# Transposing by DMA instead of on TensorE in an eight-core decoder-trunk kernel: x, x2, keys, heads' output and x3

## The chip, the cores and the metric

The kernel runs on the 8 cores of one Trainium2 chip. Each core works on its own share of the batch, and the cores exchange nothing. The metric is device microseconds of the slowest core; lower is better.

## What is computed

One layer of a hybrid decoder trunk, cut here to what the change touches. D_MODEL is 1024; each core has 2048 prompt tokens (one sequence) and 64 sample tokens (16 sequences of 4).

```python
xn = rmsnorm(h, norm_mix)
q, fg, iv, og, ca, cg = split(xn @ w_in, 6)                # six blocks of 512 columns
forget = lb + (1 - lb) * sigmoid(fg)
o, s_new = hgrn2_scan(silu(q), 1 - forget, iv, log(forget), s0)   # 4 heads, 128x128 state each
o_a = rmsnorm(o, hgrn_out_norm) * silu(og)                 # per head
z = depthwise_conv31(ca * sigmoid(cg)) + bias
o_b = silu(layernorm(z) * gain + bias)
h = h + concat(o_a, o_b) @ w_out
xn2 = rmsnorm(h, norm_ffn)
h = h + (silu(xn2 @ w_gate) * (xn2 @ w_up)) @ w_down
gate = sigmoid(rmsnorm(h, norm_ple) @ w_ple_gate)
h = h + gate * (p @ w_ple_proj)
y = rmsnorm(h, norm_final)
```

The outputs are y and the new recurrent and convolution states, for prompt and samples.

## The kernel before, in words

The order of the work is written out by hand, one program for each engine (`sync`, `pool`, `pe`, `act`, `dve`), tied together by semaphores: `N(name, ...)` raises one, `W(name, ...)` is waited for. The program is built twice, so that a wait may name a signal that comes later in the text. TensorE's eight PSUM banks are six for matmuls (`pg`, handed out in turn by `Banks.take`; a bank's next user waits until its last content has been read) and two for transposes (`pt`).

Tokens come in 17 tiles: 0 to 15 are 128 prompt tokens each, 16 is the 64 sample tokens. Tokens lie on partitions when a tile is loaded (x) or when `out_proj` leaves it (x2, the first residual sum). Matmuls contract over partitions, so the normalised tile is turned first: eight 128x128 transposes on TensorE into PSUM (`transposes`, L711 to L718), which VectorE copies to SBUF, multiplied by the norm weight of each feature (`turned`, L1682).

**Stage one** works in four groups g of four tiles. For a group, PE runs `in_chunk` for the blocks f, q, v, og, cg, ca (four chunks of eight matmuls each), two `k_turn` (16 transposes of the keys, copied out by ScalarE's `k_out`), four `scores`, four `updates` (which read the turned keys in `ks`), three `out_proj` of the group before, four `out_tile`, `conv`, and four `cat_turn` (four transposes each of the heads' output `ctok`, copied and scaled into `cat` by VectorE's `cat_out`). The x tiles of the next group are turned between these (`transposes(4 * g + 4, "xT", ...)` and so on). The first chunk of block f waits for the last x tile of its group. x2 tiles 0 to 7 are turned into `x2st`, stored to DRAM (`store_x2`) and loaded back into `xn2T[0]` and `xn2T[1]` once the input weights under them have been used (`load_x2`); tiles 8 to 15 go straight to `xn2T[2]` and `xn2T[3]`. `xtok` is a pair of buffers that all x and x2 tiles go through, in the order of the list `XTOK`; whoever writes it waits for the transposes of two tiles before.

In group 0 VectorE's order is: two `scores_out`, `x_norm(4)`, `conv_in(0, 0)`, `x_norm(5)`, `scores_out(0, 2)`, `conv_in(0, 1)`, `scores_out(0, 3)`, then `state_step` 0 to 3 with `x_turned(4)` and `x_turned(5)` among them, `conv_in(0, 2)`, `conv_in(0, 3)`, `x_turned(6)`, `x_turned(7)`. ScalarE normalises x tiles 6 and 7 and all x2 tiles (`to_xtok`).

**Stage two**, `unit`, is the feed-forward gate and up projection, from about 320 us, with the sample tokens' work among its first 28 units. **Stage three**, from 675 us, is for each tile i: `down(i, 0)` (22 matmuls), `gates(i - 2)` (20 matmuls), `down(i, 1)`, and `turn3(i - 1)`, eight transposes of x3; ScalarE squares and scales x3 (`h2_norm`), VectorE copies the turned x3 out (`x3_turned`, L2135). After the loop the sample tokens' sums and tile 15 follow.

**SyncE's queue** issues most DMAs in a fixed order, and a wait in it holds all that stand behind. Before the group loop: `load_x(4)`, `load_x(5)`, a wait for the weights of block ca, `load_x(6)`, `load_x(7)`. In a group: `store_u` and `load_u4` (the convolution's input goes through DRAM to be shifted), x loads, `store_h` and `load_h` of the residual, `store_x2`, `load_x2` at the end of group 2. POOL issues the weight loads and computes the reciprocal roots (`rstd`).

## Time and profile before

| | |
|---|---|
| median of 3 timed runs | 928.11 us |
| lowest and highest of them | 927.27 and 1047.93 us |
| the profiled execution | 925.66 us |
| span of its slowest core (core 5), first to last instruction | 924.0 us |
| spans of the 8 cores | 920.2 to 924.0 us |
| PE busy | 886.1 us (96%) |
| DVE, ACT, POOL busy | 436.1, 383.1, 163.1 us |
| granted TensorE clock, mean | 0.993 |

A busy time is the sum of an engine's instructions; matmuls overlap in the pipeline, so that a mean duration times a count is more than the time that they take. Line numbers (L717) are those of the kernel before. An arrow in a row, as in `[0.89 <-ACT z L1246]`, tells how long the engine was idle ahead of the instruction and what ended the idle time.

### The profile page before, as it was taken

The page shows a single profiled execution, that of the slowest core. Times are in us where ns is not written, and L with a number is a line of the kernel's source. Part 1 is how long each engine was busy: PE and PEld are TensorE (multiplying, and loading weights), DVE is VectorE, ACT ScalarE, POOL GpSimd, SP SyncE. Part 2 cuts the span into 40 slices and gives each one's busy share as a digit, 9 for nine tenths or more (in the row PEclk, how much of TensorE's full clock was granted, in tenths as well). Part 3 has the DMA queues.
Part 4 walks back from the last instruction along what each step waited for, and adds up shares of the span by engine and source line. Part 5 has one row for each costly group of instructions (what it writes and reads, how often), then busy time and mean ns, then how long its engine had stood idle before and what let it go on. Part 6 is the DMA issues. An engine that isn't in the chain of part 4 may idle for free.

```text
span 924.0 us, 17029 instructions; the slowest of 8 cores (920.2 to 924.0 us)
## 1 busy us (share of the span) xinstructions
PE 886.1 (96%) x5791; PEld 460.4 (50%) x5791; DVE 436.1 (47%) x670; ACT 383.1 (41%) x679; POOL 163.1 (18%) x289
## 2 busy tenths in 40 slices
PE   3999999999999999999999999999999999999995
PEld 2454455445455544444764645646454444444463
DVE  3375587487566754597322211212213444444445
ACT  2674766685475556545321211111123333333323
POOL 6413103101300311232110000100011122121112
PEclk9998999999999999999999999999999999999998
DMA  9966637506667683953099860410641232332311
GB/s 184 157 158 143 108 70 227 163 13 167 184 79 167 167 225 101 192 149 92 13 146 168 120 92 1 63 30 1 91 103 32 68 97 71 75 95 52 97 61 58
DMA packets 70124, 98.81 MB, mean 107 GB/s; under 512 B 4363, under 2 KB 53131, under 8 KB 70025
## 3 DMA queue, kind: packets, MB, share of 16 engines
q1 hardware_dynamic: 40409, 68.33, 26.6%
q0 software_dynamic: 29632, 29.40, 23.1%
q8 instruction: 50, 0.82, 0.4%
q14 instruction: 33, 0.27, 0.1%
HBM read 100.83 MB, written 27.13 MB: 138 GB/s over the span
## 4 chain that ended last, share of the span: by engine, by line
PE 80%; DVE 7%; issue 5%; ACT 4%; DMA 2%; POOL 1%; DVEq 0%; ACTq 0%; SPq 0%; POOLq 0%
PE pg L879 31%; PE pg L1161 16%; PE pg L735 10%; PE pg L1187 6%; PE pg L852 4%; PE pg L767 3%; PE pg L1195 1%; PE pt L717 1%; DMA hist<-sc 1%; DVE L L1757 1%; PE pg L733 1%; PE pt L1178 1%; DMA hst<-xp 1%; ACT V L1246 1%; ACT L L1247 1%
## 5 line engine op out<-in xcount | busy, mean ns | idle before, releaser
L879 PE MATMUL pg<-xn2T,slot 128*128 128x512 bf16 (+1 forms) x1600 | 289.3, 342 | 0.0
L879 PEld LDWEIGHTS pg<-xn2T,slot 128*128 128x128 bf16 x1600 | 155.3, 98 | 128.9 <-issue 3.8
L1991 DVE TENSOR_TENSOR hid<-hid,pg 128x512 bf16<-128x512 bf16 (+1 forms) x110 | 65.3, 594 | 207.7 <-PE pg L879 202.2
L1161 PE MATMUL pg<-wdn,hid 128*128 128x512 bf16 x704 | 156.7, 379 | 0.0
L1246 ACT ACTIVATE hid<-pg 128x512 bf16<-128x512 f32 (+1 forms) x110 | 57.3, 521 | 220.9 <-PE pg L879 220.9
L1161 PEld LDWEIGHTS pg<-wdn,hid 128*128 128x128 bf16 x704 | 68.3, 98 | 79.3
L520 POOL TENSOR_SCALAR ss<-ss 128x1 f32<-128x1 f32 (+1 forms) x65 | 23.8, 366 | 376.1 <-ACT junk L1246 195.3
L735 PE MATMUL pg<-xnT_odd,win 128*128 128x512 bf16 x256 | 60.6, 392 | 2.6 <-DVE xnT_odd L1682 1.6
L2128 DVE TENSOR_TENSOR hd<-hd,pg 128x512 f32<-128x512 f32 x32 | 22.0, 688 | 82.3 <-PE pg L1161 82.3
L735 PE MATMUL pg<-xnT_even,win 128*128 128x512 bf16 x256 | 59.1, 388 | 1.9 <-DVE xnT_even L1682 1.5
L1187 PE MATMUL pg<-wpgs,xn3T 128*128 128x512 bf16 x256 | 60.5, 379 | 0.0
L852 PE MATMUL pg<-wout,cat 128*128 128x512 bf16 x256 | 56.4, 379 | 0.0
L2144 DVE TENSOR_TENSOR yb<-yb,pg 128x512 f32<-128x512 f32 x32 | 21.9, 687 | 44.4 <-ACT yb L1246 44.4
L735 PEld LDWEIGHTS pg<-xnT_odd,win 128*128 128x128 bf16 x256 | 24.9, 100 | 34.7 <-issue 9.1
L735 PEld LDWEIGHTS pg<-xnT_even,win 128*128 128x128 bf16 x256 | 25.0, 100 | 33.1 <-issue 5.9
L1246 ACT ACTIVATE yb<-pg 128x512 f32<-128x512 f32 x33 | 19.6, 596 | 50.7 <-PE pg L1187 48.3
L1187 PEld LDWEIGHTS pg<-wpgs,xn3T 128*128 128x128 bf16 x256 | 24.8, 98 | 29.6
L852 PEld LDWEIGHTS pg<-wout,cat 128*128 128x128 bf16 x256 | 24.8, 98 | 28.9
L522 POOL TENSOR_TENSOR ss<-ss,mhalf 128x1 f32<-128x1 f32 (+1 forms) x65 | 36.7, 564 | 10.0 <-POOL ss L520 0.8
L1246 ACT ACTIVATE xn<-hd 128x1024 bf16<-128x1024 f32 x16 | 16.9, 1057 | 46.9 <-DVE hd L2128 46.9
L717 PE MATMUL pt<-ident_b,xtok 128*128 128x128 bf16 (+1 forms) x264 | 20.7, 229 | 14.0 <-DVE xtok L1841 12.9
L1246 ACT ACTIVATE ybj<-hd 128x1024 bf16<-128x1024 f32 x16 | 16.9, 1056 | 36.1 <-DVE hd L2150 32.6
(254 smaller groups left out, 1118.7 us busy)
## 6 DMA issues: line engine op xcount, KB each, us to landing
u<-uds SPq DMA_DIRECT2D x64, 135.0 KB, 3.5
hst<-xp SPq DMA_DIRECT2D x16, 512.0 KB, 7.2
h1s<-hst SPq DMA_DIRECT2D x16, 512.0 KB, 3.8
hd<-h1s SPq DMA_DIRECT2D x16, 512.0 KB, 5.7
yp<-yb SPq DMA_DIRECT2D x15, 512.0 KB, 3.8
xst<-xp SPq DMA_DIRECT2D x11, 512.0 KB, 6.7
win<-w_in POOLq DMA_DIRECT2D x5, 1024.0 KB, 24.6
slot<-wg POOLq DMA_DIRECT2D x5, 1024.0 KB, 13.1
```

The costliest lines, as they stand in the source:

```text
L520: e.tensor_scalar(out=ss[:r, n, i:i + 1], in0=ss[:r, n, i:i + 1], scalar1=1.0 / D, scalar2=EPS, op0=ALU.mult, op1=ALU.add).then_inc(*N("ms ...
L522: e.tensor_tensor(out=ss[:r, n, i:i + 1], in0=ss[:r, n, i:i + 1], in1=mhalf[:r, 0:1], op=ALU.pow).then_inc(*N("rs%d" % n, i))
L717: ins = e.transpose(out=pk[:, k * r:(k + 1) * r], in_=xtok[:r, at_, k * 128:(k + 1) * 128], identity=ident_b[:r, :r])
L735: ins = e.matmul(bk[:], lhsT=w[:, k, 128 * n:128 * n + 128], rhs=xnT_of(g)[:, k, :], start=(k == 0), stop=(k == 7))
L767: ins = e.matmul(bk[32 * b:32 * b + 32, :], lhsT=diag[:, c, 8 * b + m, :], rhs=u4[:, c % 2, b, 4 * m:4 * m + 512], start=(m == 0), stop=(m ...
L852: ins = e.matmul(bk[:], lhsT=lhs, rhs=wout[:, half, k, :], start=(k == 0), stop=(k == 7))
L879: ins = e.matmul(bk[:, :cn], lhsT=w[:, k, 128 * n:128 * n + 128], rhs=xn2T[min(col, 3)][:, k, c0 - 512 * min(col, 3):c0 - 512 * min(col, 3 ...
L1161: ins = e.matmul(bk[:], lhsT=hid[:, k, tok(i)], rhs=wd[:, k, 512 * half:512 * half + 512], start=(k == 0), stop=(k == 21))
L1187: ins = e.matmul(bk[:], lhsT=xn3T[:, i % 2, k, :], rhs=wpg[:, half, k, :], start=(k == 0), stop=(k == 7))
L1246: return e.activation(out=out, in_=in_, func=func, scale=scale, **more)
L1991: e.tensor_tensor(out=h_, in0=h_, in1=B.at(("ff", k_, 1))[:, :cn], op=ALU.mult).then_inc(*N("hid", k_))
L2128: e.tensor_tensor(out=hd[i % 4][:r, sl], in0=hd[i % 4][:r, sl], in1=B.at(("dn", i, half))[:r, :], op=ALU.add).then_inc(*N("h2", i, half))
```

## The change

Twelve x tiles (4 to 15), sixteen x2 tiles (0 to 15), the keys of all four groups, the heads' output of all four groups and fifteen x3 tiles (0 to 14) are turned by `dma_start_transpose`, issued by SyncE, which writes the turned tile into SBUF where the matmuls read it. TensorE's transposes of them go, and so do the copies out of PSUM. x tiles 0 to 3 and 16, and x3 of tile 15, are still turned on TensorE.

A norm weight can't be applied in a copy any more. So three weights are loaded as rows spread over all partitions (`gmix`, `gffn`, `gple`), and one VectorE instruction multiplies a token-major tile by the reciprocal root of each token and by the weight of each feature. x2 and x3 are scaled by VectorE in place of ScalarE, x tiles 6 and 7 too. `cat_out` becomes a scaling in place in SBUF, and moves to the next group. x2 tiles 0 to 7 are stored token-major, and turned on their way back from DRAM. At the end three instructions move.

```diff
     def sync(e):
...
+        def turn_x(i):
+            k = XTOK_AT[("xT", i)]
+            e.wait_ge(*W("xn1", i))
+            if i >= 8:
+                e.wait_ge(*W("in_ps", i // 4 - 2, "ca", 3))
+            e.dma_start_transpose(out=xnT_of(i // 4)[:, :, 128 * (i % 4):128 * (i % 4) + 128], in_=xtok[:, k % 2, :]).then_inc(*Dm("xtok_out%d" % (k % 2), "xT", i))
+        def out_x2(i):
+            k = XTOK_AT[("x2T", i)]
+            e.wait_ge(*W("xn2", i))
+            if i < 8:
+                e.dma_start(out=x2s[tok(i), :], in_=xtok[:, k % 2, :]).then_inc(*Dm("xtok_out%d" % (k % 2), "x2T", i))
+                return
+            g = i // 4
+            e.wait_ge(*W("inS_ps", "cg" if g == 2 else "ca"))
+            e.dma_start_transpose(out=xn2T[g][:, :, 128 * (i % 4):128 * (i % 4) + 128], in_=xtok[:, k % 2, :]).then_inc(*Dm("xtok_out%d" % (k % 2), "x2T", i))
+        def turn_k(g):
+            e.wait_ge(*W("nk", g, 3))
+            for h in H4:
+                e.dma_start_transpose(out=ks[:, h, 0, :].rearrange("p (c t) -> p c t", t=128), in_=qk[:, h, 1, :]).then_inc(*Dm("kt_in%d" % (h // 2), g, h))
+        def turn_cat(g, cs):
+            for c in cs:
+                e.wait_ge(*W("ctok", g, c, 3))
...
+                e.dma_start_transpose(out=cat[:, :, 0, 128 * c:128 * c + 128], in_=ctok[:, c, :]).then_inc(*Dm("ct_in", g, c))
         def load_x2(g, name):
             e.wait_ge(*W("inS_ps", name))
...
+            for i in range(4 * g, 4 * g + 4):
+                k = XTOK_AT[("x2T", i)]
+                e.wait_ge(*W("xtok_out%d" % (k % 2), "x2T", i))
+                e.dma_start_transpose(out=xn2T[g][:, :, 128 * (i % 4):128 * (i % 4) + 128], in_=x2s[tok(i), :]).then_inc(*Dm("x2_in%d" % g, i))
         e.wait_ge(*W("w_ca"))
         load_x(6)
         load_x(7)
+        e.wait_ge(*W("consts_all"))
+        for gain, row in ((gmix, nmix), (gffn, nffn)):
+            e.dma_start(out=gain[:], in_=row.partition_broadcast(128)).then_inc(*Dm("g_in"))
         for g in range(NG):
+            turn_k(g)
+            if g == 0:
+                turn_x(4)
+                turn_x(5)
+            elif g < 3:
+                turn_x(4 * g + 6)
+                turn_x(4 * g + 7)
             store_u(g, 0)
             store_u(g, 1)
             load_u4(g, 0)
...
+            if g == 0:
+                turn_x(6)
             store_u(g, 2)
             load_u4(g, 1)
             store_u(g, 3)
             if g == 0:
+                turn_x(7)
                 load_x(8)
                 load_x(9)
                 load_u4(g, 2)
                 load_u4(g, 3)
+                turn_cat(0, range(4))
                 load_x(10)
                 load_x(11)
+                turn_x(8)
+                turn_x(9)
                 continue
...
             load_h(i0 + 3)
+            out_x2(i0)
             load_u4(g, 2)
+            out_x2(i0 + 1)
             store_h(i0 + 3)
             load_u4(g, 3)
-            if g < 3:
-                store_x2(g - 1, 0)
+            turn_cat(g, range(2))
+            out_x2(i0 + 2)
+            turn_cat(g, (2, 3))
+            out_x2(i0 + 3)
...
+        def turn_x3(i):
+            e.wait_ge(*W("xn3", i))
+            if i >= 2:
+                e.wait_ge(*W("pg_ps", i - 2, 1))
+            e.dma_start_transpose(out=xn3T[:, i % 2, :, :], in_=xn3[i % 2][:]).then_inc(*Dm("x_in%d" % (i % 2), "x3", i))
...
             if i + 4 < NT:
                 load_hd(i + 4)
+            if i + 2 < 15:
+                turn_x3(i + 2)
     def pe(e):
...
         turns_and_scores(0)
         in_chunk(0, "ca", 0)
         in_chunk(0, "ca", 1)
+        in_chunk(0, "ca", 2)
+        in_chunk(0, "ca", 3)
         for c in range(4):
             updates(0, c)
-        transposes(4, "xT", "xnT")
-        transposes(5, "xT", "xnT")
-        in_chunk(0, "ca", 2)
-        in_chunk(0, "ca", 3)
-        transposes(6, "xT", "xnT")
         for c in range(4):
             out_tile(0, c)
-        transposes(7, "xT", "xnT")
         in_chunk(1, "f", 0)
...
             down(i, 1)
-            if i:
-                turn3(i - 1)
     def act(e):
...
+            gate(15, (0,))
             sq_S(3)
-            gate(15, (0,))
     def dve(e):
...
+        def h_norm(i):
+            k = XTOK_AT[("x2T", i)]
+            e.wait_ge(*W("rs1", i))
...
+            e.wait_ge(*xtok_free(k))
+            e.scalar_tensor_tensor(out=xtok[:, k % 2, :], in0=hst[:, i % 3, :], scalar=ss[:, 1, i:i + 1], in1=gffn[:], op0=ALU.mult, op1=ALU.mult).then_inc(*N("xn2", i))
         def cat_out(g, c):
-            e.wait_ge(*W("ct_ps", 4 * g + c))
...
+            e.wait_ge(*W("ct_in", g, 3))
+            sl = cat[:, :, 0, 128 * c:128 * c + 128]
+            e.tensor_scalar(out=sl, in0=sl, scalar1=vec[:, 32:33], scalar2=None, op0=ALU.mult, op1=ALU.bypass).then_inc(*N("cat", g, c))
         def x_norm(i):
...
+            if 4 <= i < 16:
+                if i == 4:
+                    e.wait_ge(*W("g_in"))
+                e.scalar_tensor_tensor(out=xtok[:, k % 2, :], in0=x_home(i), scalar=ss[:, 0, i:i + 1], in1=gmix[:], op0=ALU.mult, op1=ALU.mult).then_inc(*N("xn1_v", i))
...
             gains(g)
             if g:
+                for c in range(4):
+                    cat_out(g - 1, c)
                 z_scaled(g - 1, 0)
                 z_scaled(g - 1, 1)
-                if g < 3:
-                    x_turned(4 * g + 4)
...
                 state_step(0, 2)
-                x_turned(4)
+                x_norm(6)
                 state_step(0, 3)
-                x_turned(5)
                 conv_in(0, 2)
                 conv_in(0, 3)
-                x_turned(6)
-                x_turned(7)
+                x_norm(7)
...
         for i in range(15):
+            if i:
+                h2_norm(i - 1)
             h2(i, 0)
...
-        out_y(14)
-        gain_S(3)
         for half in range(2):
...
             if half == 0:
...
+                gain_S(3)
...
         mean_S(3)
+        out_y(14)
```

`xtok_free(k)` is the wait for the DMA (for x tiles 0 to 3 and 16: for TensorE's transposes) that last read the buffer. ScalarE's `k_out`, `x_norm` and `h_norm` go, and so does its scaling in `h2_norm`; VectorE's new `h2_norm(i)` scales x3 with `gple` in one instruction.

## Rows read from the trace of the kernel before

**Rows 1.** The page, its first part: busy time, share and instructions

```profile
PE 886.1 (96%) x5791; PEld 460.4 (50%) x5791; DVE 436.1 (47%) x670; ACT 383.1 (41%) x679; POOL 163.1 (18%) x289
```

**Rows 2.** Stretches: us, PE, PEld, DVE, ACT, POOL busy, clock, DMA share, GB/s

```profile
74.00:78.00 4.00, 3.50 (x9) 1.30 (x10) 2.81 (x8) 1.19 (x2) 2.42 (x4) 0.50 0.90 200
...
450.00:675.40 225.40, 225.40 (x1329) 129.91 (x1328) 47.85 (x84) 42.36 (x84) 12.18 (x14) 1.00 0.50 73
```

**Rows 3.** Groups of instructions: TensorE's transposes, all forms

```profile
L717 PE MATMUL pt<-ident_b,xtok 128*128 128x128 bf16 (+1 forms) x264 | 20.7, 229 | 14.0 <-DVE xtok L1841 12.9 <-ACT ks L1246 0.6 <-ACT xtok L1246 0.4
...
L1178 PE MATMUL pt<-ident_b,xn 128*128 128x128 bf16 x128 | 9.8, 219 | 0.0
...
L827 PE MATMUL pt<-ident_b,ctok 128*128 128x128 bf16 x64 | 5.4, 219 | 2.0 <-DVE cat L1813 1.9
...
L777 PE MATMUL pt<-ident_b,qk 128*128 128x128 bf16 x64 | 4.5, 219 | 0.6 <-DVE xnT_odd L1682 0.3 <-DVE xnT_even L1682 0.3
```

**Rows 4.** The chain that ended last: start, us, what (stage three, and group 1)

```profile
131.56 0.89 PE pt L717 x16
...
703.92 4.75 PE pg L1161 x22
709.12 4.75 PE pg L1161 x22
```

**Rows 5.** Timeline, group 0: start, us, engine, instruction, idle ahead of it

```profile
56.44 0.80 SPq L329 DMA_DIRECT2D xst_b<-xp  x2
...
58.54 0.76 DVE L1841 TENSOR_SCALAR xtok<-xst,ss 128x1024 bf16<-128x1024 f32 x1 [0.39 <-POOL ss L522]
...
61.30 1.06 ACT L1246 ACTIVATE junk<-xst_b 128x1024 bf16<-128x1024 f32 x1 [0.93 <-DMA xst_b<-xp]
...
62.60 1.06 ACT L1246 ACTIVATE junk<-xst_b 128x1024 bf16<-128x1024 f32 x1 [0.15 <-DMA xst_b<-xp]
...
67.60 0.68 DVE L1790 TENSOR_TENSOR Yg<-Y,gm 128x512 f32<-128x512 f32 x1
...
71.31 2.53 SPq L365 DMA_DIRECT2D u<-uds  x4
...
74.50 6.43 PE L735 MATMUL pg<-xnT_odd,win 128*128 128x512 bf16 x16 [1.58 <-DVE xnT_odd L1682]
```

**Rows 6.** DMA issues: KB each, median us from issue to landing

```profile
u<-uds SPq DMA_DIRECT2D x64, 135.0 KB, 3.5
...
xn2T<-x2s SPq DMA_DIRECT2D x4, 512.0 KB, 11.4
...
gfin<-nfin SPq DMA_DIRECT2D x1, 512.0 KB, 4.4
```

**Rows 7.** Groups of instructions: VectorE's scaling with a weight row, its copies

```profile
L2158 DVE SCALAR_TENSOR_TENSOR yb<-hd,ss,gfin 128x1024 f32<-128x1024 f32 x15 | 19.1, 1277 | 0.9 <-POOL ss L522 0.9
...
L1682 DVE TENSOR_TENSOR xnT_even<-pt,vec 128x1024 bf16<-128x1024 bf16 x8 | 9.7, 1218 | 0.1
...
L1813 DVE TENSOR_SCALAR cat<-pt,vec 128x512 bf16<-128x512 bf16 x16 | 7.0, 479 | 6.7 <-PE pt L827 6.7
```

**Rows 8.** Timeline, group 1

```profile
120.00 0.68 DVE L1771 SCALAR_TENSOR_TENSOR qk<-t,L 128x512 bf16<-128x512 f32 x1
...
125.53 0.81 ACT L1247 ACTIVATE cat<-z,vec 128x512 bf16<-128x512 f32 x1 [0.56 <-DVE z L1829]
...
127.08 0.87 PE L785 MATMUL pg<-qk 128*128 128x128 bf16 x8 [0.89 <-ACT z L1246]
...
135.75 1.06 PE L796 MATMUL pg<-V,ks 128*128 128x128 bf16 x16
```

**Rows 9.** Timeline, group 3: PE's sample block og, and its first updates

```profile
276.34 1.10 PE L750 MATMUL pg<-xnS,win 128*128 128x64 bf16 x32
...
295.91 1.16 PE L796 MATMUL pg<-V,ks 128*128 128x128 bf16 x8
```

**Rows 10.** Timeline, the end: VectorE's last output row of tile 14

```profile
911.96 1.28 DVE L2158 SCALAR_TENSOR_TENSOR yb<-hd,ss,gfin 128x1024 f32<-128x1024 f32 x1 [0.92 <-POOL ss L522]
```

More of the change, by code:

```diff
@@ L1044, in pe @@
         conv(0, 2)
-        for c in range(4):
-            cat_turn(0, c)
         in_chunk(1, "q", 2)
@@ L1099, in pe @@
             in_chunk(g + 1, "f", 3)
-            transposes(i0 + 3, "x2T", "x2st")
             conv(g, 3)
-            for c in range(4):
-                cat_turn(g, c)
             in_chunk(g + 1, "q", 0)
@@ L1936, in dve @@
                 x_norm(9)
-                for c in range(4):
-                    cat_out(0, c)
                 continue
@@ L1974, in dve @@
                 break
-            x2_turned(i0 + 2)
-            x2_turned(i0 + 3)
-            for c in range(4):
-                cat_out(g, c)
+            h_norm(i0 + 3)
             if g == 1:
```

226 lines of the change are left out of this document (79 added, 147 removed).

## The prediction

> **What bounds the kernel now.** I read the page first: PE is busy for 886.1 of 924.0 us, DVE for 47%, ACT for 41% [rows 1]. The stretches come next: from 450.00 to 675.40 PE is busy for 225.40 of 225.40 us at full clock [rows 2]. So nearly every microsecond of PE's work is a microsecond of the time, and PE's instructions are the first thing to count. The timelines at the seams of stage one then tell where PE stands still and for whom: there a wait decides, and PE work that is taken out ahead of a wait saves nothing.
>
> **What PE loses.** Transposes are 264 + 64 + 64 + 128 [rows 3], of which 40 for x tiles 0 to 3 and 16 and 8 for x3 of tile 15 stay: 472 go, or 59 packs of eight. The mean of 219 to 229 ns is a latency, since transposes overlap in the pipeline. What a pack takes from the path is read in stage three: `down(i, 1)` starts at 703.92 and lasts 4.75, the next matmuls start at 709.12, and only eight transposes lie between [rows 4]: 709.12 - 708.67 = 0.45 us. Sixteen in group 1 take 0.89 [rows 4]. I take 0.446 us for a pack: 59 x 0.446 = 26.3 us. At that, all of it on the path, the profiled execution would be 925.7 - 26.3 = 899.4. Three places change this sum.
>
> **Group 0, up to block f of group 1.** This is where I expect the change to lose. SyncE issues `load_x(6)` and `load_x(7)` at 56.44 to 57.24 [rows 5], as it must wait for block ca's weights ahead of them. Behind them now stand the loads of `gmix` and `gffn`, 512 KB each, then the keys' four turns. VectorE's `x_norm(4)` waits for both loads, and behind it in VectorE's order stand `conv_in(0, 0)`, `x_norm(5)`, `scores_out(0, 2)` and all that frees PE's banks for `updates`. Before, `x_norm(4)` began at 58.54 [rows 5]. x tiles 6 and 7 were there at about 61.30 and 62.60 by their squares on ACT [rows 5], so one load of this size follows another by 1.3 us: the two rows land at 62.6 + 2 x 1.3 = 65.2. The low end is 62.4 (a row of this kind alone took 4.4 us [rows 6], from 58.0), the high end 69.4 (11.4 us, the slowest row of 512 KB [rows 6]). From `x_norm(4)` to the end of `x_norm(7)` VectorE has four scalings at 1.28 us [rows 7] (5.1), six others of 512 columns (four `conv_in`, two `scores_out`) at 0.68 to 0.69 with hardly a gap (4.1), and four state steps, one of one and three of two such instructions with 0.1 between (5.6): 14.8 us, so 80.0. SyncE can't turn tile 7 at once: `store_u(0, 2)`, `load_u4(0, 1)` (2.53 us of issues [rows 5]) and `store_u(0, 3)` stand ahead, which ends near 80.9. The trace has no DMA transpose. I take for one tile the 3.5 us of the nearest row, a shifted load of 135 KB issued in fours [rows 6], with 2 and 5.7 (half of 11.4) as ends. So block f of group 1 starts near 84.5 and not at 74.50 [rows 5]: +10 us. The low end is +3 (no wait for the rows at all: 58.5 + 14.8 + 0.9 + 3.5 = 77.7), the high end +16 (69.4 + 14.8 + 0.9 + 5.7 = 90.8). The six packs that go in this stage are in this difference already. PE comes cold out of the pause, but it does so now as well: in 74 to 78 us its granted clock is 0.50 of 2.4 GHz, the lower level [rows 2], behind an idle time of 1.58 us [rows 5] and shorter ones before. I add nothing for it.
>
> **The keys and the first half of groups 1 and 2.** The keys must be in `ks` when `updates` begin. In group 1 the last key is ready at 120.68, `updates` began at 135.75 [rows 8] and will begin some 3 us earlier: 12 us for four transfers of 128 KB, whose four issues and one landing of 3.5 us fit. In group 0 SyncE reaches the keys at 58 us only, but there `updates` wait for banks until after 69 us anyway, by the sum above. Up to the third `scores`, however, PE is not the bound in these groups: it stood still for 0.89 us for a bank that ACT had to free [rows 8], and ACT had come from `ln_out` after 0.56 us of waiting for VectorE's scaled z [rows 8]. Four packs lie ahead of that point in each of the two groups (two x tiles, the keys). Without them PE waits longer and begins at most 0.56 us earlier, as on VectorE two copies of 1.22 us go but four `cat_out` come (0.48 us each from PSUM [rows 7], less from SBUF perhaps). I take 0.3 us a group: 8 packs (3.6 us) give 0.6.
>
> **The rest of stage one, and stage two's start.** 59 - 6 - 8 = 45 packs are left, the 15 of x3 among them: 45 x 0.446 = 20.1 us, as PE is dense around them. PE's wait of 1.9 us for the copy out of `cat` goes too [rows 3], of which I take 1.5. VectorE loses 28 copies of 1.22 us and wins 43 scalings of 1.28, of which 15 replace ACT's in stage three and its 15 copies of the same length; in stage one its work is nearly the same and ACT's falls, so neither becomes a bound there. x tiles 8 to 15 are turned at least half a group ahead of their use by the order of the queue. x2 of tiles 8 to 15 is needed by unit 8 and unit 24, so its price is nothing; if a turn took 10 us it would still be. In group 3 the queue is fuller: the turns of x2 tiles 4 to 7 wait for the sample block og, at 277.4 us, the keys' turns stand behind them, and `updates` began at 295.91 [rows 9], so 18.5 us, less one for packs gone and one landing of 2 to 3: 1.5 MB in 15 us. That holds above 100 GB/s. In this stretch I put 0.
>
> The Trainium skill speaks on the speed of such a transfer with two voices. "VectorE: DVE Perf Modes", section "The three transpose paths", gives 390 ns to a 128x128 on TensorE and 1309 ns by DMA; "Advanced Engine Details and Errata", section "X-Bar Transpose (TRN2)", says that on trn2 they are as fast as ordinary DMAs. The first price in series would be an estimated 10.5 us for a tile and 21 us for a group's keys, and would turn this change into a loss; TensorE's own price in this trace, 0.056 us in a stream, is far under that page's, so I take its figures as those of one lone operation.
>
> **Stage three and the end.** The 15 packs of x3 are counted. A turned x3 has to be there for `gates`, three blocks of 4.75 us [rows 4] and one of gates after `down(i, 1)`, over 14 us; the scaling of 1.28 us [rows 7], the small steps ahead of it and the transfer need about 8 by my estimate. If that cover were gone, each late microsecond would count 15 times. At the end VectorE wrote tile 14's row (1.28 us at 911.96 [rows 10]) and a gain (0.69) ahead of tile 15's gates. Behind the change the first stands after them, and tile 15's sigmoid goes ahead of a square on ACT. The gain of 0.69 moves behind half of that work and stays. I take 1.5 us, from 0 to 2.
>
> **Sum.** -20.1 - 0.6 - 1.5 - 1.5 + 10 = -13.7. The profiled execution of 925.66 us becomes 912.0. It lies 2.4 us under the median of 928.11, so a median is forecast at **914 us**. The likeliest case's own range is 906 to 921 (group 0 at +3 to +16). About 2% is what a measurement of this kernel can tell from no change: 909.5 and 946.7 are the borders.
>
> **Rivals.** (a) Group 0 costs little or nothing. For it speaks that a weight row alone landed in 4.4 us [rows 6], so the two may come quickly, and that a delay there may be taken up again by ACT and VectorE, which are not full. Against it: PE bounds what follows, and a bound engine takes nothing up. With +3 in place of +10 the median is 907; with 0, 904. With all 59 packs on the path and waits gone as well it is 925.7 - 26.3 - 3.0 + 2.4 = 899. (b) Slower than before: DMA transposes are slow, and the keys of group 3 come late behind x2 tiles 4 to 7 in SyncE's queue. At the rate of the slowest row of 512 KB (11.4 us, 45 GB/s) the 1.5 MB take 34 us, 19 more than there are; group 0 pays 2 more, which gives 914 + 21 = 935. It passes the time before from 50 GB/s downward (1.5 MB in 30 us, 15 late). For it speaks that no row here shows such a transfer; against it, that even shifted loads of 135 KB land in 3.5 us. (c) The turns are fast but hold SyncE's queue, so that `load_u4` for the last two convolutions of a group comes late. Their four issues alone take 2.53 us [rows 5]; at 2 us late in each of four groups that is 8 us and 922. (d) The change moves nothing, as PE waits for the same chains of ACT and VectorE in every group: against it stand 225 full us in stage two and stage three without a single wait of PE there. I give it no chance of its own.
>
> **Chances.** Forecast and its own range 0.50, with (c) 0.57; (a) 0.33; (b) 0.10. Faster by over 2%, 0.35: nearly all of (a) and the lower edge of the forecast. Within 2%, 0.58. Slower by over 2%, 0.07, most of (b), at rates under that of the row. The range that should hold 8 in 10 is 901 to 930.
>
> **What would show it.** After the change: no transposes of tiles on PE but 48 (and those of the samples' keys and states); the gap of 0.45 us gone behind every `down(i, 1)` in stage three; `x_norm(4)` at about 65 us with a wait for a DMA of `gffn`, and PE's block f of group 1 at 84 us; a wait of 2 to 3 us ahead of the third `scores` in groups 1 and 2; no wait for keys. I'm wrong if PE waits for `ks`, `cat` or `xn3T`, if block f of group 1 starts before 78 us, or if a tile of stage three gets shorter by anything but 0.45 us.

## The result, and the profile after

The changed kernel is slower. It took 944.69 us (the profiled run) and 940.42 us, the kernel before 925.92 to 928.11; the ratio is 1.0167, with a 95% interval from 1.0105 to 1.0228. Runs in which the cores of one die had a lower clock and were slower for it, two of the four here, are left out in all that follows. The sign is thus sure, and whether it passes 2% isn't. The forecast was 914 us, with 901 to 930 as the range, so the result lies outside it, in the other direction. The span went from 924.0 to 943.0 us.

PE has the work that it was to have. The first part of the page of the changed kernel:

```profile
PE 869.1 (92%) x5319; PEld 436.0 (46%) x5319; DVE 433.8 (46%) x661; ACT 339.3 (36%) x637; POOL 164.0 (17%) x289
```

It is the answer to [rows 1]: 472 instructions fewer and 17.0 us less busy, but 92% of a longer span. (The 59 packs were 26.3 us of the path; busy time fell by less, and the mean granted clock fell from 0.993 to 0.970, so that a part of what stayed ran slower.) The groups of transposes, against [rows 3]:

```profile
L795 PE MATMUL pt<-ident_b,xtok 128*128 128x128 bf16 (+1 forms) x40 | 4.4, 283 | 12.5 <-DVE xtok L1831 12.5
L1216 PE MATMUL pt<-ident_b,xn 128*128 128x128 bf16 x8 | 0.6, 219 | 0.0
```

The 48 that were to stay are there, and no others of tiles. So the change does what it says, and time went to waits. PE's waits, what it waited for, us in total, times and the longest:

```profile
PE pt L795 <- DVE xtok L1831: 12.5, 4, 10.1
PE pg L988 <- DMA hist<-sc: 12.3, 1, 12.3
PE pg L869 <- DVE scm L1762: 7.4, 2, 6.8
PE pg L848 <- DVE hst L1726: 6.7, 3, 2.9
PE pg L881 <- DVE u L1734: 5.3, 1, 5.3
PE pg L857 <- ACT z L1281: 3.7, 2, 1.8
PE pg L969 <- POOL dgS L648: 3.4, 1, 3.4
PE pg L816 <- DMA xnT_odd<-xtok: 2.9, 1, 2.9
...
PE pg L869 <- DMA ks<-qk: 2.2, 2, 1.8
```

The first and the seventh were there before, and so were 1.8 of the 3.7 us for `z`. The largest new one is in no term of the prediction: 12.3 us for `hist`, the convolution history of the samples, which the change doesn't touch. It comes in four tiles of 240 KB, which SyncE loads and PE turns, one ahead of each of units 8 to 11 of stage two; below they are the history tiles 0 to 3, or the first to the fourth.

To see where the time went, the same six events of PE are read from the records of every core, and their median over the eight cores taken, in us from the span's start. This evens out the cores of the changed kernel, whose spans lie between 931.2 and 943.0 us.

| kernel | block f of group 1 | norm sums of group 0 | history tile 0 | history tile 2 | first `down` | end |
|---|---|---|---|---|---|---|
| before | 75.1 | 99.6 | 371.9 | 381.6 | 674.5 | 923.0 |
| changed | 85.8 | 109.7 | 373.9 | 399.4 | 694.4 | 935.3 |
| difference | +10.7 | +10.1 | +2.0 | +17.7 | +19.9 | +12.3 |

Four steps can be read off: group 0 costs 10.7; groups 1 to 3 give back 8.7, where 15.5 were forecast; between the first history tile and stage three 17.9 are lost, where nothing was forecast; stage three and the end give 7.6, where 8.2 were forecast. Together these are the +12.3 of the last column; forecast were -13.7, and the 26.0 us between the two are 17.9 of the history's stretch, 6.8 of groups 1 to 3, 0.7 of group 0 and 0.6 of the end.

**Group 0.** The timeline of the changed kernel, VectorE, TensorE and SyncE:

```profile
57.72 8.29 SPq L393 DMA_TRANSPOSE ks<-qk  x4
...
76.18 1.23 SPq L354 DMA_TRANSPOSE xnT_odd<-xtok  x1
...
66.26 1.28 DVE L1828 SCALAR_TENSOR_TENSOR xtok<-xst,ss,gmix 128x1024 bf16<-128x1024 f32 x1 [8.88 <-DMA gffn<-nffn]
...
78.61 1.28 DVE L1828 SCALAR_TENSOR_TENSOR xtok<-xst_b,ss,gmix 128x1024 bf16<-128x1024 f32 x1
...
85.23 6.55 PE L816 MATMUL pg<-xnT_odd,win 128*128 128x512 bf16 x16 [2.85 <-DMA xnT_odd<-xtok]
```

Against [rows 5], `x_norm(4)` starts at 66.26 and not at 58.54, after 8.88 us of waiting for the rows of gains; the last normalisation ends at 79.89, and f starts at 85.23 (forecast: 65.2, 80.0 and 84.5). The clock of 84 to 88 us is 0.50, as in [rows 2], so 1.2 GHz:

```profile
84.00:88.00 4.00, 2.77 (x7) 1.04 (x8) 3.38 (x12) 0.00 (x0) 2.40 (x4) 0.50 0.84 279
```

**Groups 1 to 3.** Rows of the changed kernel's timeline in group 1, SyncE, VectorE and TensorE, which stand beside [rows 8] in time:

```profile
148.93 6.88 SPq L346 DMA_DIRECT2D h1s<-hst  x3
156.69 0.33 SPq L342 DMA_DIRECT2D hst<-xp  x1
...
155.33 1.28 DVE L1691 SCALAR_TENSOR_TENSOR xtok<-hst,ss,gffn 128x1024 bf16<-128x1024 f32 x1
...
164.21 1.29 DVE L1726 TENSOR_TENSOR hst<-hst,pg 128x512 f32<-128x512 f32 x2 [1.29 <-DMA hst<-xp]
...
165.15 2.53 PE L848 MATMUL pg<-u,diag 128*32 128x512 bf16 x32 [2.89 <-DVE hst L1726]
```

The reload of the buffer of h waits for its normalisation, which now is VectorE's and stands behind three residuals. So it is issued at 156.69; the kernel before issued it earlier:

```profile
149.27 0.33 SPq L335 DMA_DIRECT2D hst<-xp  x1
```

The fourth residual waits for that reload, and `conv(1, 1)` for a bank that the residual frees: 2.89 us. Ahead of the third scores PE waits 1.83 us for z in group 1 (0.89 in [rows 8]), foreseen as 2 to 3.

**From the first history tile to the last.** SyncE, GpSimd and TensorE of the changed kernel:

```profile
379.49 0.38 SPq L346 DMA_DIRECT2D h1s<-hst  x1
380.03 3.70 SPq L365 DMA_TRANSPOSE xn2T<-xtok  x2
383.83 0.72 SPq L346 DMA_DIRECT2D h1s<-hst  x1
386.22 10.61 SPq L365 DMA_TRANSPOSE xn2T<-xtok  x2
396.93 2.76 SPq L513 DMA_DIRECT2D shp<-Y  x4
399.78 0.93 SPq L495 DMA_DIRECT2D hist<-sc  x2
...
382.47 0.98 POOL L639 DMA_DIRECT2D slot<-wg  x1
383.45 0.88 POOL L639 DMA_DIRECT2D slot<-wu  x1
...
406.41 1.03 PE L988 MATMUL pg<-ident_f,hist 120*128 120x120 f32 x4 [12.29 <-DMA hist<-sc]
```

and of the kernel before:

```profile
373.49 5.49 SPq L435 DMA_DIRECT2D hist<-sc  x2
...
369.48 0.98 POOL L561 DMA_DIRECT2D slot<-wg  x1
...
386.67 0.60 PE L920 MATMUL pg<-ident_f,hist 120*128 120x120 f32 x4 [0.17 <-DMA hist<-sc]
```

Before, SyncE reached the third and fourth history load at 373.49. Now the four turns of x2 tiles 12 to 15 stand ahead of them in its queue. The row of 10.61 us is the last two: 3.84 us of issuing at 386.22, a wait until 392.05 for VectorE's normalisation of tile 15, which had itself waited until 390.65 for the turn of tile 13 to empty its buffer, and 4.66 us of issuing at 392.17. 2 MB of weights had been issued at 382.47 to 384.33. The loads go out at 399.78, land 6.5 us later, and PE stands still until 406.41. (The core shown is the slowest, 7.3 us behind that of the kernel before at history tile 0 already. On the median of the cores the third load goes out at 392.5, and at 372.6 before.) In that stretch (380 to 417 us) PE is busy for 22.2 of 37 us, and the granted clock is 0.77 of 2.4 GHz on the average, after a stretch at full clock:

```profile
380.00:417.00 37.00, 22.21 (x103) 10.04 (x101) 10.27 (x16) 12.28 (x25) 6.70 (x8) 0.77 1.00 198
```

So the wait itself is 12.3 of the 17.9 us. Behind it PE worked from 406.4 to 412 at a granted clock of 0.50, the lower level, which costs another 2.8 us (an estimate: half of the 5.6 us).

**Stage three.** A row of the chain of the changed kernel, against [rows 4]:

```profile
730.45 9.50 PE pg L1199 x44
```

44 matmuls without a gap, where 0.45 us for the transposes lay between two blocks of 22. That was right to the digit.

### The profile page after: what moved, and what is told of

It reads as the page before. It is cut to its first block, busy times and chain, and to the rows that moved or that the text cites. A ratio compares the mean times of both kernels' runs of the same rounds, so it can differ in the third digit from the quotient of the medians.

```text
span 943.0 us, 16017 instructions; the slowest of 8 cores (931.2 to 943.0 us)
## 1 busy us (share of the span) xinstructions
PE 869.1 (92%) x5319; PEld 436.0 (46%) x5319; DVE 433.8 (46%) x661; ACT 339.3 (36%) x637; POOL 164.0 (17%) x289
## 4 chain that ended last, share of the span: by engine, by line
PE 70%; DMA 12%; DVE 5%; issue 5%; SPq 4%; ACT 1%; POOL 1%; DVEq 0%; ACTq 0%; POOLq 0%
PE pg L947 28%; PE pg L1199 16%; PE pg L816 6%; PE pg L1225 5%; PE pg L918 4%; DMA win<-w_in 4%; PE pg L848 3%; PE pg L814 2%; SPq L411 2%; DMA slot<-wu 2%; DMA hst<-xp 2%; PE pg L1233 1%; DMA gffn<-nffn 1%; DMA xn2T<-xtok 1%; DMA hist<-sc 1%
## 5 line engine op out<-in xcount | busy, mean ns | idle before, releaser
L947 PE MATMUL pg<-xn2T,slot 128*128 128x512 bf16 (+1 forms) x1600 | 293.3, 345 | 0.3 <-DMA slot<-wu 0.3
L947 PEld LDWEIGHTS pg<-xn2T,slot 128*128 128x128 bf16 x1600 | 156.4, 99 | 133.3 <-issue 10.1
L1970 DVE TENSOR_TENSOR hid<-hid,pg 128x512 bf16<-128x512 bf16 (+1 forms) x110 | 65.2, 593 | 216.4 <-PE pg L947 212.7
L1199 PE MATMUL pg<-wdn,hid 128*128 128x512 bf16 x704 | 154.4, 379 | 0.0
L598 POOL TENSOR_SCALAR ss<-ss 128x1 f32<-128x1 f32 (+1 forms) x65 | 18.0, 276 | 374.5 <-ACT junk L1281 190.8
L600 POOL TENSOR_TENSOR ss<-ss,mhalf 128x1 f32<-128x1 f32 (+1 forms) x65 | 39.2, 603 | 9.9 <-POOL ss L598 0.4
L848 PE MATMUL pg<-u,diag 128*32 128x512 bf16 x512 | 31.9, 392 | 6.8 <-DVE hst L1726 6.7
L2117 DVE SCALAR_TENSOR_TENSOR xn<-hd,ss,gple 128x1024 bf16<-128x1024 f32 x16 | 20.6, 1285 | 25.8 <-POOL ss L600 25.8
## 6 DMA issues: line engine op xcount, KB each, us to landing
slot<-wg POOLq DMA_DIRECT2D x5, 1024.0 KB, 12.6
```

The source lines that it names most:

```text
L600: e.tensor_tensor(out=ss[:r, n, i:i + 1], in0=ss[:r, n, i:i + 1], in1=mhalf[:r, 0:1], op=ALU.pow).then_inc(*N("rs%d" % n, i))
L848: ins = e.matmul(bk[32 * b:32 * b + 32, :], lhsT=diag[:, c, 8 * b + m, :], rhs=u4[:, c % 2, b, 4 * m:4 * m + 512], start=(m == 0), stop=(m ...
L947: ins = e.matmul(bk[:, :cn], lhsT=w[:, k, 128 * n:128 * n + 128], rhs=xn2T[min(col, 3)][:, k, c0 - 512 * min(col, 3):c0 - 512 * min(col, 3 ...
L1199: ins = e.matmul(bk[:], lhsT=hid[:, k, tok(i)], rhs=wd[:, k, 512 * half:512 * half + 512], start=(k == 0), stop=(k == 21))
L1970: e.tensor_tensor(out=h_, in0=h_, in1=B.at(("ff", k_, 1))[:, :cn], op=ALU.mult).then_inc(*N("hid", k_))
L2117: e.scalar_tensor_tensor(out=xn3[i % 2][:], in0=hd[i % 4][:], scalar=ss[:, 2, i:i + 1], in1=gple[:], op0=ALU.mult, op1=ALU.mult).then_inc( ...
```

## The experiments

Each kernel was timed beside the kernel before. The ratio to it stands with its interval.

**1. The history loads ahead in the queue.**

```
-        store_h(15)
-        out_x2(14)
-        out_x2(15)
-        for h in H4: ...            # stores of Y
         load_hist(2)
+        store_h(15)
+        out_x2(14)
         load_hist(3)
+        out_x2(15)
+        for h in H4: ...
```

> Only SyncE's order at the start of the feed-forward is changed: the third and fourth history load stand ahead of the turns of x2 14 and 15, and the four stores of Y behind them. Theory (order of the queue): in the changed kernel these loads stood behind the turns and were issued at 399.8 us, TensorE waited 12.3 us for them (at 394 to 406) and came out of the wait at the lower clock; issued at about 385 and 391 they are there in time, the stretch from 380 to 420 us gives back 12 to 16 us, and the kernel takes about 928 us (925 to 932), against 942 of the changed one. Rival (bandwidth): the DMA engines are full there with weights and turns, so the loads land as late as before or the x2 turns take the wait over; the time stays at 937 or more.

Measured: 936.51 us, ratio 1.0096 (1.0078 to 1.0114). Both were half right. SyncE, GpSimd and TensorE:

```profile
385.29 0.54 SPq L495 DMA_DIRECT2D hist<-sc  x1
...
391.53 0.66 SPq L495 DMA_DIRECT2D hist<-sc  x1
393.23 6.21 SPq L365 DMA_TRANSPOSE xn2T<-xtok  x1
...
382.60 0.98 POOL L639 DMA_DIRECT2D slot<-wg  x1
...
404.76 1.03 PE L988 MATMUL pg<-ident_f,hist 120*128 120x120 f32 x4 [7.10 <-DMA hist<-sc]
```

The loads went out when they should. The third was there in time; the fourth, issued at 391.53, was waited for until 404.76, 13 us later. So the place in the queue is a part of it, and the transfer itself another. It landed (404.62) right behind the turn of x2 14 that stands ahead of it in the queue (issued at 388.27, landed at 404.50).

**2. The gains earlier**, by moving the two loads ahead of the wait for `w_ca`.

> Only the two loads of the gains are moved: ahead of the loads of x 6 and 7 and of the wait for the last piece of the input weights, so they are issued at about 48 us and not at 56.8. Theory: the normalisation of x 4 then doesn't wait 8.9 us for them, the first matmul of f of group 1 starts at about 78 us (85.2 in the changed kernel, 74.5 in the kernel before), and that is kept to the end: about 936 us (933 to 939). Rival: the keys' four turns (8.3 us of SyncE) and the gains' own 1 MB ahead of the last weights and x tiles set the start as much as the gains do; f starts at 83 or later and the time stays at 940 to 943.

Measured: 935.72 us, 1.0084 (1.0068 to 1.0101). The saving is the theory's, its place isn't quite: f of group 1 starts at 82.0 on the median core (85.8), as `x_norm(4)` still waits 6.9 us for the rows of gains, which landed only at 64.55 (why so late isn't separated: weights and x tiles move at the same time); 5.1 us are gained at the first history tile and 4.1 at `down`.

**3. The normalisation and the reload of h earlier.**

```
-            residual(i0 + 1)
-            residual(i0 + 2)
             h_norm(i0)
+            residual(i0 + 1)
+            residual(i0 + 2)
...
-            store_h(i0 + 2)
             load_h(i0 + 3)
+            store_h(i0 + 2)
```

> In groups 1 to 3 the normalisation of h of the first tile stands two residuals earlier on VectorE, and the reload of the fourth residual tile ahead of the third store in SyncE's queue. Theory: in the changed kernel the reload was issued 7 us late (156.7 against 149.3 before), the fourth residual waited for it, and the convolution of chunk 1 waited for that residual 2.9 us at most and 6.7 us over three groups; this wait goes, and the kernel takes 936 us (934 to 939). Rival: the same few us come back as the wait for x2 or the keys of group 3 later in the same group, because SyncE's queue is the bound there; 940 to 943.

Measured: 941.2 us, 1.0147 (1.0121 to 1.0172): the rival's. PE's wait for that residual fell only from 6.7 to 5.3 us, and the first history tile came at 374.6 (373.9). Alone this edit does nothing that can be measured.

**4. Plain copies in place of turns.** Each `e.dma_start_transpose(out=..., in_=...)` became `e.dma_start` with the same tiles, so that nothing is turned and the output is wrong; the order of the queue and the bytes are the same.

> Every transposing DMA is a plain copy of the same bytes between the same places in the same order of the queue; so the x, keys, heads' output, x2 and x3 are not turned and the output is not the reference's. Theory A (the form is dear): what costs is that each turn holds SyncE 1.2 us and more (the keys' four 8.3 us, the eight from DRAM 20.3 us) and moves small pieces; as copies they take 0.35 us each, the keys' and x2 waits go, and the time falls to 926 to 932. Theory B (order and dependences): the late steps are the gains' landing, the reload behind the normalisation, and the history loads behind the last x2, which stay as they are; the time falls by 3 us or less from 942, but for what SyncE's queue gives in the stretch 380 to 420 us; 936 to 941.

Measured: 939.83 us, 1.0132 (1.0107 to 1.0158), so theory B. SyncE in group 0 and in group 3:

```profile
60.71 3.53 SPq L393 DMA_DIRECT2D ks<-qk  x4
...
276.97 13.97 SPq L411 DMA_DIRECT2D xn2T<-x2s  x8
```

The keys' four issues take 3.5 us in place of 8.3, and the eight from DRAM 14.0 in place of 20.3 (278.02 to 298.28 in the changed kernel). The turned form does hold SyncE longer. But this is worth 2 us at `down` on the median core, and the intervals of the two kernels overlap; with copies PE still waited 11.4 us for the history.

**5. Four history tiles in SBUF, loaded early.**

```
-    hist = at("hist", HID + 58368, [128, 2, 512], F32)
+    hist = at("hist", HID + 58368, [128, 4, 512], F32)
...
         load_hist(1)
+        load_hist(2)          # wait: the layer norm's squares are read
+        load_hist(3)
```

> The changed kernel with four history tiles in SBUF instead of two (the second pair lies where the layer norm's squares lay), so that all four are loaded in a row at the start of the feed-forward, ahead of everything that waits for x2; nothing else differs. Theory: what the stretch from 373 to 417 us lost was the wait of TensorE for the third and fourth history tile (12.3 us), whose loads stood behind the turns of x2, and the lower clock after it, and moving them in the same queue gave only half of it back because the fourth load, issued at 391.5, shared the DMA engines with the 2 MB of weights that were issued at 382.6 and took 13 us to land; with the loads issued at about 360 there is no such wait: drift against the kernel before at 400 us about +9 in place of +26.4 and +20.6, time about 926 us (923 to 930). Rival: the x2 turns and the weights themselves are late there and take the wait over (at unit 12, or at the normalisation that waits for a turn); 933 or more.

Measured: 927.32 us, 1.0011 (1.0000 to 1.0022), the theory's number. At `down` the median core is at 678.9 where the changed kernel is at 694.4: 15.5 us come from loads that the change never names. With this one edit the change is level with the kernel before; the 13 us to the forecast are still missing.

**6. The gains apart, and VectorE's order in group 0.**

```
         load_x(4)
+        e.dma_start(out=gmix[:], ...)        # gffn: after load_x(9)
         load_x(5)
...
-                x_norm(4)
-                conv_in(0, 0)
-                x_norm(5)
                 scores_out(0, 2)
-                conv_in(0, 1)
                 scores_out(0, 3)
+                conv_in(0, 0)
+                x_norm(4)
+                conv_in(0, 1)
+                x_norm(5)
```

> The changed kernel with the gain of x loaded between x 4 and x 5, ahead of the last piece of the input weights, the gain of h loaded only after x 9, each waited for alone, and on VectorE the four masks of group 0's scores and the first convolution input ahead of the normalisations of x 4 and x 5. Theory: in the changed kernel these stood behind a normalisation that waited 8.9 us, and TensorE waited 7.4 us for the masks (6.8 in one wait) and 5.3 for the convolution input; both waits fall below 2 us, f of group 1 starts at 77 to 80 us, and the time is 930 to 933 us. Rival: once the gains are early (that alone gave 7 us) the order on VectorE gives nothing more, as the keys' turns end at 67 us; 935 to 936.

Measured: 934.99 us, 1.0097 (1.0077 to 1.0118), no different from experiment 2: the rival. f of group 1 starts at 81.8 (82.0 there). The wait for the masks is gone from PE's waits, and a longer one for a turn stands in its place:

```profile
PE pg L881 <- DVE u L1736: 6.0, 1, 6.0
PE pg L816 <- DMA xnT_odd<-xtok: 4.6, 1, 4.6
```

**7. Stage three's part alone, on the kernel before**: the turns of x3, the gain `nple` on VectorE and the new last order; x, keys, heads' output and x2 as before.

> The kernel before with only the last stage's part of the change: x3 of tiles 0 to 14 normalised token-major on VectorE and turned by DMAs, and the last sums in the other order. Theory: in the last stage nothing is late on the way, so each of 15 packs of transposes gives its 0.45 us, and the end gives about 1.5: 927 less 8, about 919 us (917 to 921). Rival: the stage's gain in the changed kernel (period 13.81 against 14.26 us) was partly the lateness of what came before, and alone it gives half, 923 us.

Measured: 918.51 us, 0.9917 (0.9899 to 0.9935), the theory's number. Stage three's part is a gain of 8 us in the change as it stands, and the rest of it a loss.

**8. Seven edits together**: 3, 5 and 6, and three more:

```
+        pair(1, (0,))                      # wg alone, ahead of the squares' waits
         for s in range(4):
             rstd(1, 12 + s, W("ss1", 12 + s))
-        pair(1)
+        pair(1, (1,))
...
+        h_norm(12)                         # behind residual(13)
+        residual(14); unit(6); residual(15); h_norm(13)
...
             turn_k(g)
+            if g == 3:
+                load_x2(1, "og")
```

> The changed kernel with seven edits of order and place together: four history tiles loaded early; the gains and VectorE's order of group 0 as in the run beside it; the first tile's normalisation and the reload of h earlier in groups 1 to 3; the first half of the second weight pair issued ahead of the waits for the last squares; the normalisation of h 12 right behind residual 13 and residual 15 ahead of the normalisation of h 13; the keys of group 3 ahead of the second four x2 turns from DRAM. Theory: the waits are separate, so 942 less 16 (history) less 10 (gains and order) less 2 to 5 (the rest) gives 912 to 916 us, below both kernels. Rival: they cover each other, and what is left is group by group the late turns; 920 or more.

Measured: 926.91 us, 1.0008 (0.9995 to 1.0021). It missed by 11 us, and the profile says where. SyncE, VectorE and TensorE:

```profile
369.28 0.38 SPq L346 DMA_DIRECT2D h1s<-hst  x1
...
382.46 1.28 DVE L1695 SCALAR_TENSOR_TENSOR xtok<-hst,ss,gffn 128x1024 bf16<-128x1024 f32 x1 [10.50 <-DMA xn2T<-xtok]
...
384.56 1.03 PE L990 MATMUL pg<-ident_f,hist 120*128 120x120 f32 x4 [7.46 <-DVE oS L2013]
```

x2 12 was written at 355.3, but its turn stood in SyncE's queue behind the reloads and the store of h 14 and went out at 369.8. The normalisation of h 14 needs its buffer and held VectorE for 10.5 us, with all behind it.

**9. The same, with the turns first.**

```
         store_h(12)
+        out_x2(12)
         load_h(15)
         store_h(13)
+        out_x2(13)
         load_h(16)
         store_h(14)
-        out_x2(12)
-        out_x2(13)
```

> The kernel with the seven edits and one more in SyncE's queue: the turns of x2 12 and 13 stand right behind the stores of h 12 and 13, ahead of the reload and the stores that wait for later tiles. Theory: in the seven-edit kernel TensorE came to the first history tile 5.6 us earlier than in the kernel before and to the third 8.6 us later, because VectorE's normalisation of h 14 waited 10.5 us (to 382.5) for the turn of x2 12, which was written at 355.3 but issued only at 369.8, behind the store of h 14, and everything of that stage on VectorE stood behind it; issued at about 356 the turn has landed before it is asked for, and 10 to 13 us go: 914 to 917 us, below the kernel before and the kernel with x3's part alone (918.5). Rival: the turn itself is slow while the second half of the weights and the h tiles move, and the same wait comes at the next tile (h 15); 922 or more.

Measured: 919.14 us, 0.992 (0.9898 to 0.9942). The wait is gone; 7.8 of the 10 to 13 us came, and the time lies 2 us above the theory's range. VectorE and SyncE:

```profile
356.63 2.64 SPq L365 DMA_TRANSPOSE xn2T<-xtok  x1
...
374.26 1.28 DVE L1695 SCALAR_TENSOR_TENSOR xtok<-hst,ss,gffn 128x1024 bf16<-128x1024 f32 x1
```

**10. And group 0's convolution inputs ahead of its state steps on VectorE.**

> The kernel of the run beside it, and in group 0 on VectorE the last two convolution inputs ahead of the four state steps, with the normalisations of x 6 and x 7 one step earlier. Theory: TensorE's 5.9 us of waiting for the third convolution input in group 0 goes, and the first f of group 1 starts 2 to 3 us earlier (median of the cores 80.8 in the seven-edit kernel, 75.1 before): 911 to 915 us, 2 to 3 below the run beside it. Rival: f of group 1 waits for the turns of x 6 and x 7 and not for VectorE's order, as each of the two buffers is free only when the turn before has landed; no difference to the run beside it.

Measured: 917.32 us, 0.9905 (0.9873 to 0.9938). The intervals overlap, and f of group 1 starts at 80.7 (81.6): not told apart from experiment 9, so the rival is the better one.

**11. Only experiment 5 and the turns first.**

> The changed kernel with only two edits: four history tiles loaded early, and the turns of x2 12 and 13 issued right behind the stores of h 12 and 13. Theory: with four history tiles alone (927) the stretch from the first to the third history tile still took 13.9 us on the median core against 9.7 in the kernel before, and the start of the stage is level with it, so the turns' place is worth 3 to 5 us: 922 to 924 us. Rival: without the earlier gains VectorE is late by itself there and the turn isn't what is waited for; 926 to 927.

Measured: 926.82 us, 1.0005 (0.9995 to 1.0015), as experiment 5: the rival. The same edit is worth 7.8 us in the kernel of experiment 8 and nothing here. In experiment 5 the turn of x2 12 went out at 378.24, 2.6 us ahead of the weights (380.81), and VectorE waited 1.02 us for it; in experiment 8 it went out at 369.82 with 1 MB of weights right behind it (369.94), and VectorE waited 10.50 us. The distance to the weights is the likely reason for the difference, but no run changes it alone in either kernel. The row of experiment 5:

```profile
383.79 1.28 DVE L1691 SCALAR_TENSOR_TENSOR xtok<-hst,ss,gffn 128x1024 bf16<-128x1024 f32 x1 [1.02 <-DMA xn2T<-xtok]
```

(VectorE of experiment 5, the normalisation of h 14.)

**12. Experiment 1 with half of the weights earlier** (the edit of `pair(1)` shown in 8).

> The changed kernel with the history loads ahead in SyncE's queue (as in the first run of that edit, 936.5 us) and the first half of the second weight pair, 1 MB, issued on GpSimd's queue at about 340 us, ahead of its waits for the last squares of h, in place of 382.6. Theory: what was left of the wait there (7.1 us, the last history load issued at 391.5 and landed at 404.8) was the 2 MB of weights issued just before it; with 1 MB of them gone the load lands some 5 us sooner, the wait is 3 us or less, and the time is 930 to 933 us. Rival: the load is slow because SyncE's own queue is full of turns (8 turns' and 4 stores' descriptors), not because of the weights; the wait stays at 6 us or more, 935 to 937.

Measured: 929.16 us, 1.002 (1.0008 to 1.0033), against 936.51 in experiment 1: the theory, and a little more. TensorE at the fourth history tile, whose load went out at 388.43:

```profile
397.95 0.60 PE L989 MATMUL pg<-ident_f,hist 120*128 120x120 f32 x4 [2.26 <-DMA hist<-sc]
```

9.5 us from issue to use, against 13.2. On the median of the cores the fourth load landed 8.2 us after its issue, against 14.2 in experiment 1, so the weights' traffic is a good part of what made it slow. It isn't all. The load again landed right behind the turn of x2 14 ahead of it in the queue, 0.2 us on each core (0.1 to 2.6 in experiment 1), and that turn took 11.7 us, against 16.1. In the kernel before, the same 2 MB are issued 4 us ahead of the third load and 9 ahead of the fourth, with no turn in the queue, and they landed in 8.7 and 7.9 us. So the load is slow where a turn stands ahead of it and the weights slow both; the rival's part (the queue full of turns) isn't refuted.

**13. Group 0 undone, in the kernel of experiment 9.** k_turn, k_out, x_norm and x_turned of group 0 and the order of PE and VectorE there are those of the kernel before, and `gmix` is loaded behind x 7:

```
-            turn_k(g)
+            if g:
+                turn_k(g)
...
-                turn_x(4)
-                turn_x(5)
...
+        transposes(4, "xT", "xnT")
+        transposes(5, "xT", "xnT")
```

> The kernel with eight edits, in which group 0's part of the change is undone: x tiles 4 to 7 and group 0's keys are turned by TensorE again (6 packs), with VectorE and ScalarE as in the kernel before; groups 1 to 3, x2 and x3 keep their DMA turns. Theory: those 6 packs (2.7 us) buy a delay of 6 us on the median core, and f of group 1 starts at 75 us again in place of 81.5; most of it is kept: 912 to 915 us against 919. Rival: the groups that follow have slack for it (each of them took back 2 to 4 us on the way to 370 us), so that a start 6 us earlier is worth 2 us or less there: 917 to 919.

Measured: 910.12 us, 0.9808 (0.9793 to 0.9824). That is the fastest kernel of the study, below both and below stage three's part alone. It exceeds the theory: 6 packs on PE and 9.0 us less. Turns, gains and order go back together, so the 9.0 us are those of group 0's part as a whole. Of PE's waits only those of the kernel before and small ones are left:

```profile
PE pg L845 <- DVE hst L1758: 3.7, 3, 1.4
PE pg L863 <- ACT z L1295: 3.7, 2, 1.8
```

The medians over the cores, as in the first table:

| kernel | block f of group 1 | history tile 0 | history tile 2 | first `down` | end |
|---|---|---|---|---|---|
| 1, history loads ahead | 87.3 | 373.8 | 387.5 | 689.8 | 930.4 |
| 2, gains earlier | 82.0 | 368.8 | 395.4 | 690.3 | 930.9 |
| 4, plain copies | 87.4 | 372.9 | 398.1 | 692.4 | 933.2 |
| 5, four history tiles | 87.3 | 372.7 | 386.5 | 678.9 | 919.8 |
| 7, x3 alone | 75.3 | 371.4 | 381.6 | 674.3 | 915.7 |
| 8, seven edits | 80.8 | 366.5 | 388.0 | 680.6 | 921.3 |
| 9, turns first | 81.6 | 366.9 | 378.9 | 671.6 | 912.2 |
| 12, half of the weights | 86.7 | 373.3 | 388.3 | 683.4 | 924.0 |
| 13, group 0 undone | 75.3 | 359.3 | 370.7 | 663.2 | 904.0 |

## Why the prediction was wrong

**The packs.** 472 transposes and 0.446 us for each eight were right, and in stage three nearly all of it arrived: 7.6 us with the end, against 8.2, and 8 us in experiment 7 by itself.

**Group 0** was right in size (+10.7 against +10) and in mechanism. Two parts of it differ. The keys' four issues hold SyncE for 8.29 us, which wasn't priced; they end at 66.01, ahead of the end of the normalisation of x 4 (67.54), so in the changed kernel they don't delay its turn yet. Experiments 2 and 6 show that with earlier gains f starts only some 4 us sooner: behind the wait for the gains stands the chain of the keys' issues, two buffers of `xtok` and four turns. Rival (a)'s argument that something takes the delay up is refuted by experiment 13, where f starts 6.3 us earlier and the whole is 9.0 us shorter.

**"x2 of tiles 8 to 15 is needed by unit 8 and unit 24, so its price is nothing; if a turn took 10 us it would still be."** This is the step that failed: a term put at nothing, where the stretch lost 17.9 us. It asked when the turned tile is read. It did not ask what stands behind the instruction that turns it: the history loads on SyncE, and on VectorE the next normalisation, which needs the buffer that the turn empties. PE asks for the late history tiles ahead of units 10 and 11, and not of unit 24. Experiment 5 takes the first of the two away and gives 15.5 us at `down`; experiments 8 and 9 show the second one, 7.8 us, in a kernel that comes to this place earlier; with experiment 5's edit alone it is worth nothing (experiment 11), so of the changed kernel's loss it has no shown part. In the changed kernel the late loads landed 6.7 and 6.9 us after their issue (medians of the cores; 8.7 and 7.9 before), so there the delay is their place in the queue. Moving them ahead in it (experiment 1) gets only 4.6 of the 15.5 us, as the fourth load then goes out between turns and 2 MB of weights and lands in 14.2 us; 1 MB of weights moved away (experiment 12) gets 6.4 more (`down` at 683.4). Rival (c) had the mechanism (turns hold SyncE's queue), but named `load_u4`; no wait for `u4` is among PE's waits. It priced 8 us, in the wrong stage.

**"In this stretch I put 0"** (keys of group 3 behind x2 4 to 7): PE waited 2.2 us for `ks`, 1.8 of them at once. The size is small, but "no wait for keys" was among the signs, and a wait for `ks` among those of being wrong, so this step missed too. The eight turns from DRAM held SyncE for 20.3 us and landed 4.0 to 13.6 us after their issue, 4.9 in the median; the 19 us late of rival (b) did not come. The changed kernel is slower all the same, so (b) had the right sign by a wrong mechanism.

**"45 packs are left ... as PE is dense around them."** This is the second step that missed, by size. From block f of group 1 to the first history tile 15.5 us were forecast (30 of the 45 packs, the 8 packs at 0.6, and 1.5) and 8.7 came. On the slowest core the waits of PE that are new there are those for the residual behind the late reload (6.7 us over three groups), for z (3.7 in place of 1.8) and for `ks` (2.2). The wait for z had been foreseen. Experiment 3, the cure meant for the largest, took 1.4 us of it and nothing off the time. With group 0 undone and the other edits 12.8 us arrive there (75.3 to 359.3, against 75.1 to 371.9), for 30 + 8 packs. What part of this is due to which single edit isn't settled.

**Speed of a turn.** The medians from issue to landing, in the changed kernel:

```profile
ks<-qk SPq DMA_TRANSPOSE x16, 2.9
cat<-ctok SPq DMA_TRANSPOSE x16, 3.6
...
xn2T<-x2s SPq DMA_TRANSPOSE x8, 4.9
xn2T<-xtok SPq DMA_TRANSPOSE x8, 5.3
```

The estimate of 3.5 us for an x tile was good: those of x landed in 3.1 us (x tiles 4 to 7 and 12 to 15) and 4.6 (8 to 11). In experiment 4 the plain copies of the same tiles landed in 2.6, 3.7, 5.7 and 5.6 us in place of the four medians above. The Trainium skill, "Advanced Engine Details and Errata", section "X-Bar Transpose (TRN2)", has transposing transfers as fast as ordinary ones, and these medians agree; the time that their issue holds SyncE differs, as experiment 4 shows. The 1309 ns for 128x128 that the Trainium skill gives in "VectorE: DVE Perf Modes", section "The three transpose paths", would make eight of them an estimated 10.5 us in series. A tile of eight landed in 3.1 to 5.3 us here, and four in 2.9 to 3.6, so the measurement decides against taking it in series.

**The chances.** Slower than before was thought of only as rival (b) at 0.10, and the range ended at 930. Every delay was held against the cover of its own stage, and none was followed into the entries behind it in the queue.

## What to carry to other kernels

When work is moved from an engine to a DMA queue, ask first not when its result is read but what stands behind its issue in that queue, and what stands behind the instruction that needs its source buffer back; list both up to the next transfer that the busiest engine waits for. To move the delayed transfer ahead in the same queue may give little back where it lands behind such a DMA and beside a bulk load (experiment 1: 4.6 of 15.5 us); issued ahead of both it gave all 15.5 (experiment 5). Move such work first where nothing queues behind it (here stage three: 0.9917 by itself), and leave it on the engine where that engine would only wait instead (here group 0).

## What the runs showed of the hardware

- A turn of a 128x1024 tile of bf16 from SBUF held SyncE for 1.23 us where the DMA engines were half busy (at 76.18 us; share 0.54 from 76 to 78), and a plain copy of the same bytes between the same places for 0.60 us in experiment 4. While 2 MB of weights were moving, a turn held it for 6.21 us (at 393.23 in experiment 1), 3.84 and 4.66 (at 386.22 and 392.17 in the changed kernel).
- A load of 240 KB was used 13.2 us after its issue beside 2 MB of weights, and 9.5 us after it where half of these had gone ahead (experiments 1 and 12). In both it stood behind a turn and landed 0.1 to 2.6 us behind it, on every core; with the 2 MB and no turn ahead of it, in the kernel before, it landed in 7.9 us.
- PE's first matmuls behind a pause of 12.3 us ran at the lower clock: the four transposes of a history tile took 1.03 us at 406.41 against 0.57 at 389.46, and the granted clock from 406.4 to 412 was 0.50.
- A turn issued just ahead of 1 MB of weights kept its reader waiting until 12.6 us after the issue (369.8 to 382.5, experiment 8); issued 2.6 us ahead of them it was there after 5.5 us (378.2 to 383.8, experiment 5).
